# Two orders of TensorE's work in a two-layer trunk: modulation tiles in the state-space loop, and the banks of the expert gather

### What is the reference?

```python
cond = jax.nn.silu(c)
for layer in range(DEPTH):                      # DEPTH = 2, D_MODEL = 1024, SEQ = 256
    mod = cond @ ada_w[layer] + ada_b[layer]    # 1024 x 6144 weights per layer
    sh_m, sc_m, g_m, sh_f, sc_f, g_f = jnp.split(mod, 6, axis=-1)
    h = _modulate(_rmsnorm(x, norm_mix_g[layer]), sh_m, sc_m)
    m = _attn_lru_mixer(h, ...) if layer % 2 == 0 else _s5_mixer(h, ...)
    x = x + g_m[:, None, :] * m
    h = _modulate(_rmsnorm(x, norm_ffn_g[layer]), sh_f, sc_f)
    x = x + g_f[:, None, :] * _hier_moe(h, ...)  # top-1 of 4 groups, top-2 of its 4 experts
return _rmsnorm(x, final_g)

# _s5_mixer: bu = u @ b (complex), h = scan(a, bu), y = c @ h + d * u,
#            zg = gelu(y) @ glu_w + glu_b, out = zg[:, :1024] * sigmoid(zg[:, 1024:])
```

### What does the change do?

In the state-space loop one modulation tile goes between the first and the second states, one between the second and the third, and rounds 1 to 6 hold one each, numbered one higher than before; rounds 0 and 7 hold none. The gather goes through banks 0 to 3 instead of 0 and 1, so that a block waits for the evacuation of the block four ahead of it; the waits that banks 2 and 3 need move from the turning of the weights to the gather's third block. The rare overflow path keeps two banks.

```diff
-                def hg_evac(k):
+                def hg_evac(k, at):
-                    return s.activation(hg[k], bank[0], ACT.Identity, scale=modA[:, n, k:k + 1],
+                    return s.activation(hg[k], bank[at], ACT.Identity, scale=modA[:, n, k:k + 1],
                                         bias=mod[:, L, SH_F, k:k + 1])
...
-                        hg_evac(k).then_inc(S("hg_act"), 1)
+                        hg_evac(k, k % 4).then_inc(S("hg_act"), 1)
...
-            def gather_block(k, narrow):
+            def gather_block(k, narrow, at):
...
-                    last = mm(bank[k % 2].rearrange("p (e n) -> p e n", n=P)[:, :, 0:n_s], xhat[:, b, k * P:(k + 1) * P],
+                    last = mm(bank[at].rearrange("p (e n) -> p e n", n=P)[:, :, 0:n_s], xhat[:, b, k * P:(k + 1) * P],
                               pick[:, b, :, 0:n_s], start=b == 0, stop=b == NB - 1)
...
                         for k in range(KD):
-                            if k >= 2:
-                                pe.wait_ge(S(("hg_act", "hg_dve")[k % 2]), 4 * gi + k // 2)
-                            gather_block(k, narrow).then_inc(S("gathered"), 1)
+                            if k == 2:
+                                pe.wait_ge(S("grow_ready"), 2 * L + 2)
+                                pe.wait_ge(S("y_act"), 1 + e0)
+                                pe.wait_ge(S("y_dve"), 1 + e0)
+                            if k >= 4:
+                                pe.wait_ge(S(("hg_act", "hg_dve")[k % 2]), 4 * gi + k // 2 - 1)
+                            gather_block(k, narrow, k % 4).then_inc(S("gathered"), 1)
...
             states(0)
+            ada(ADA_EARLY, ADA_EARLY + 1)
             states(1)
+            ada(ADA_EARLY + 1, ADA_EARLY + 2)
             for k in range(KD):
                 if k + 2 < KD:
                     states(k + 2)
-                ada(ADA_EARLY + k, ADA_EARLY + k + 1)
+                if 1 <= k < KD - 1:
+                    ada(ADA_EARLY + k + 1, ADA_EARLY + k + 2)
                 if k == 2:
```

More of the change, by code:

```diff
@@ L819, in ffn @@
                         act.wait_ge(pe_did, k + 1)
-                        hg_evac(k).then_inc(did, 1)
+                        hg_evac(k, 0).then_inc(did, 1)
                     act.wait_ge(pe_did, KD + 1)
@@ L1231, in ffn, with hg_evac @@
                 link(v.tensor_copy(kcur, krow[:, 0, :]))
-                def hg_evac(k):
-                    return v.tensor_scalar(hg[k], bank[1], modA[:, n, k:k + 1], mod[:, L, SH_F, k:k + 1], ALU.mult, ALU.add)
+                def hg_evac(k, at):
+                    return v.tensor_scalar(hg[k], bank[at], modA[:, n, k:k + 1], mod[:, L, SH_F, k:k + 1], ALU.mult, ALU.add)
                 pt = lambda m: pickT[:, 2 * m:2 * m + 2, :].rearrange("p e t -> p (e t)")
@@ L1253, in ffn @@
                         dve.wait_ge(S("gathered"), 8 * gi + k + 1)
-                        hg_evac(k).then_inc(S("hg_dve"), 1)
+                        hg_evac(k, k % 4).then_inc(S("hg_dve"), 1)
                     weighted(kcur)
@@ L1278, in ffn @@
                         dve.wait_ge(pe_did, k + 1)
-                        hg_evac(k).then_inc(did, 1)
+                        hg_evac(k, 1).then_inc(did, 1)
                     dve.wait_ge(pe_did, KD + 1)
@@ L1732, in gather @@
                         for k in range(KD):
-                            if k >= 2:
-                                pe.wait_ge(S(("hg_act", "hg_dve")[k % 2]), 4 * gi + k // 2)
-                            gather_block(k, narrow).then_inc(S("gathered"), 1)
+                            if k == 2:
[5 more added lines that the diff above has]
+                            gather_block(k, narrow, k % 4).then_inc(S("gathered"), 1)
                     def weights():
                         pe.wait_ge(S("weight_ready"), gi + 1)
-                        pe.wait_ge(S("grow_ready"), 2 * L + 2)
-                        pe.wait_ge(S("y_act"), 1 + e0)
-                        pe.wait_ge(S("y_dve"), 1 + e0)
                         turn_weights().then_inc(S("pt_ps"), 1)
@@ L1827, in overflow @@
                             pe.wait_ge((act_did, dve_did)[k % 2], k // 2 + k % 2)
-                        gather_block(k, False).then_inc(did, 1)
+                        gather_block(k, False, k % 2).then_inc(did, 1)
                     pe.wait_ge(dve_did, 1)
```

### What does the profiler show before the change?

One profiled execution on the slowest core, in us unless ns is written; L12 is line 12 of the kernel. 1 busy time (PEld: TensorE's weight loads), 2 busy tenths in 40 slices (PEclk: granted clock), 3 DMA queues, 4 the chain that ended last, 5 costly groups with the idle time before them and its releaser, 6 DMA issues.

```text
span 906.4 us, 12807 instructions
## 1 busy us (share of the span) xinstructions
PE 835.2 (92%) x5243; PEld 450.0 (50%) x5244; DVE 302.4 (33%) x694; ACT 200.5 (22%) x329; POOL 167.4 (18%) x258
## 2 busy tenths in 40 slices
PE   3799999989999998989599999789999899999994
PEld 1377644655464643644556544434444554654651
DVE  1537332571221500521799510521000311311304
ACT  2402332511311311312500110511001212212212
POOL 2301011398434344520032100010000000000000
PEclk9999999999999999999889999989999999999998
DMA  9999999679999999997997892206866299999992
GB/s 327 329 380 308 387 375 351 234 257 398 396 396 401 395 397 400 395 392 271 401 347 254 294 354 81 106 1 215 311 241 253 95 381 396 392 397 392 394 399 95
DMA packets 126289, 285.33 MB, mean 315 GB/s; under 512 B 7092, under 2 KB 8388, under 8 KB 125992
## 3 DMA queue, kind: packets, MB, share of 16 engines
q1 hardware_dynamic: 123552, 277.88, 83.2%
q0 software_dynamic: 1984, 5.21, 1.9%
q10 hardware_dynamic: 712, 1.67, 0.5%
HBM read 279.50 MB, written 5.24 MB: 314 GB/s over the span
## 4 chain that ended last, share of the span: by engine, by line
PE 79%; DVE 7%; DMA 7%; SPq 4%; issue 1%; ACT 1%; DVEq 0%; ACTq 0%
PE PS L1632 16%; PE PS L1651 12%; PE PS L1659 8%; PE PS L1675 7%; PE PS L1937 6%; PE PS L1635 6%; DMA ring<-in_moe_w 5%; PE PS L1401 4%; PE PS L1473 3%; PE PS L1590 3%; PE PS L1371 3%; SPq L341 2%; DMA ring<-in_ab_w_in 2%; PE PS L1456 2%; PE PS L1922 2%; DVE work L1225 2%
## 5 line engine op out<-in xcount | busy, mean ns | idle before, releaser
L1651 PE MATMUL PS<-ring,work 128*64 128x512 f32 (+1 forms) x512 | 128.6, 595 | 0.3 <-DMA ring<-in_moe_w 0.3
L1632 PE MATMUL PS<-ring,hT 128*64 128x256 f32 x896 | 110.1, 389 | 5.6 <-DMA ring<-in_moe_w 5.6
L1632 PE MATMUL PS<-ring,yg 128*64 128x256 f32 x896 | 107.0, 381 | 0.0
L1246 DVE TENSOR_TENSOR work<-work,PS 128x512 f32<-128x512 f32 x32 | 22.0, 687 | 195.6 <-PE PS L1632 147.5
L1632 PEld LDWEIGHTS PS<-ring,hT 128*64 128x64 f32 x896 | 63.1, 139 | 47.8 <-issue 11.4
L1632 PEld LDWEIGHTS PS<-ring,yg 128*64 128x64 f32 x896 | 65.0, 138 | 33.1 <-issue 1.3
L1659 PE MATMUL PS<-work,xhat 128*128 128x256 f32 (+1 forms) x256 | 74.6, 440 | 7.5 <-issue 6.9
L1651 PEld LDWEIGHTS PS<-ring,work 128*64 128x64 f32 (+1 forms) x512 | 42.9, 143 | 74.9 <-issue 71.4
L1250 DVE COPY yg<-PS 128x512 f32<-128x512 f32 x32 | 22.1, 692 | 145.3 <-PE PS L1651 145.3
L1675 PE MATMUL PS<-yg,grow 64*128 64x512 f32 (+1 forms) x256 | 68.0, 606 | 0.0
L1659 PEld LDWEIGHTS PS<-work,xhat 128*128 128x128 f32 x256 | 46.8, 198 | 37.9 <-issue 21.2
(11 more groups left out here) (359 smaller groups left out, 980.7 us busy)
## 6 DMA issues: line engine op xcount, KB each, us to landing
ring<-in_moe_w SPq DMA_DIRECT2D x96, 2048.0 KB, 17.8
ring<-in_ada_w SPq DMA_DIRECT2D x20, 2048.0 KB, 17.5
work<-in_ada_w SPq DMA_DIRECT2D x4, 2048.0 KB, 15.9
ring<-in_s_glu_w SPq DMA_DIRECT2D x4, 2048.0 KB, 17.0
ring<-in_ab_w_in SPq DMA_DIRECT2D x3, 2048.0 KB, 24.1
ring<-in_ab_w_out SPq DMA_DIRECT2D x2, 2048.0 KB, 20.9
rot_tables<-work POOLq DMA_DIRECT2D x16, 256.0 KB, 5.6
ring<-rot_tables SPq DMA_DIRECT2D x2, 2048.0 KB, 11.0
```

The lines of the kernel that those rows point to most:

```text
L1246: v.tensor_tensor(he[:, e % 2, :], he[:, e % 2, :], bank[1], ALU.mult).then_inc(S("he_ready"), 1)
L1632: last = mm(dst[64 * u:64 * u + 64, 0:256], hg[k][:, e * P:e * P + 64], w[:, k, 256 * u:256 * u + 256], start=k == 0, stop=k == KD - 1)
L1651: last = mm(dst, left[:, at:at + (64 if narrow else P)], w[:, c4, h * HALF:(h + 1) * HALF], start=c4 == 0, stop=c4 == KF - 1)
```

### How fast was the old version?

| | |
|---|---|
| time, median of 3 runs (lowest to highest) | 911.52 us (909.24 to 914.15) |
| the profiled execution's own time; its span | 908.18 us; 906.4 us |
| mean granted clock of TensorE | 0.973 |
| TensorE busy | 835.2 us, 92% of the span |
| VectorE, ScalarE, GpSimd busy | 302.4, 200.5, 167.4 us |
| moved from HBM | 279.50 MB |
| chain that ended last: TensorE, VectorE, DMA | 79%, 7%, 7% |
| state-space loop, first states to last outputs | 444.7 to 519.1 us |
| last VectorE operation ahead of the last outputs ends | 513.0 us |
| first rotation table issued | 427.7 us |
| tile 18 (and the five after it) issued from | 460.9 us |

### Faster or slower?

The kernel needs nearly the same time, 0.27% more.

The kernel after takes 911.87 us (median of 20 runs, 909.59 to 916.09), the kernel before 909.38 us (20 runs, 908.17 to 914.15). The ratio is 1.0027, with a 95% interval of 1.0018 to 1.0036: 2.5 us slower, with an interval of 1.6 to 3.3 us. The time lies inside the forecast range, but the direction was missed. The profiled executions differ by more (spans of 914.4 and 906.4 us), because the one of the kernel after was the slowest of its 20, at 916.09 us. So the traces serve for stretches, and the timed runs for totals.

The account below looks back on a forecast made before the run. TensorE was taken to bound the state-space loop, the weight stream most narrow gathers. Loop (-0.5 to +2 us) and gather (-1 us) summed to about -0.5 us, no change: 910.8 us, range 906.0 to 914.3.

Parts of the forecast that it names:

- the loop (-0.5 to +2 us): State-space loop: net share of the sum after tiles fill TensorE's gaps and tile 18 is waited for, -0.5 to +2 us.
- the gather (-1 us): Narrow gathers: four banks save 0.34 us each, about three of seven count, giving -1 us.
- The wait: State-space loop, second round: TensorE waits some 5 us for tile 18, asked for at about 461 us.
- The two gaps of 2.69 and 4.42 us: Before second and third states: two tiles fill 7.1 us of idle TensorE, giving back 3.6, up to 5 us, later.
- Tile 18 would land at about 466 us: DMA queue: tile 18 lands behind six 2.1 MB transfers, 12.6 MB ending at about 460 us at 398 GB/s.
- Round one would end at 471 to 473 us: State-space loop: round one ends at 471 to 473 us instead of 469.5, with one 1.9 us tile less to come.
- The forecast's own way to slower: State-space loop: tile 18's wait drops the clock for a round, VectorE's chain slips, +3 us, 914.5 us; slower had chance 0.06.
- TensorE would run at half clock: State-space loop: after the some 5 us wait for tile 18, TensorE runs at half clock, 3.64 us a tile against 1.92.
- Four banks would save 0.34 us: Narrow gather: the next 24 matmuls take 5.76 us instead of 6.10, saving 0.34 us per gather.
- about three of the seven gathers would count: Narrow gathers: about three of seven shorten the kernel; in the others it runs on the weight stream.
- Most of what the gathers save would be waited for elsewhere: Other narrow gathers: time saved is waited for at the end, behind a weight transfer of 19.34 us.

### Why the change made it slower, and the prediction was wrong

The kernel's time was forecast as unchanged (910.8 us from 911.5), as a sum of the loop (-0.5 to +2 us) and the gather (-1 us). The stated sum of about -0.5 us would be 911.0. It became 2.5 us slower, as +4.7 us of the loop and -2.2 us of the gather, each measured alone. The wait and the faster gather had been forecast. The loop's term was wrong in both of its parts: the filled gaps give back less than was counted, and the wait is longer. That the time still lies inside the forecast range is in part luck: the gather gave 1.2 us more than forecast, against the loop's error, and the forecast was counted from 911.5 us (3 runs), where 20 runs gave 909.38.

**The main cause: TensorE is sent to a modulation tile that has not landed.** A modulation tile is 2 MB of weights that the state-space loop multiplies; number 18 is the third of the loop's eight, and is sent behind six other transfers of the same size (two rotation tables, tiles 16 and 17, and two units of the GLU weights). In each of the loop's eight rounds TensorE computes states, VectorE works on them, and TensorE turns them into outputs. With only the order of the tiles changed, TensorE stands 6.79 us in front of tile 18 (6.61 us in the whole change), and the kernel takes 4.7 us more. With the six last tiles put back into their old rounds, and the first two left in the early gaps, that wait is gone: in the traces the loop is 4.5 us shorter for it (81.71 to 77.24 us), and in the timed runs 3.1 of the 4.7 us are gone. The timed figure is the rougher one: it is 1.5 us between the medians, and the two intervals touch.

- *The two gaps of 2.69 and 4.42 us ahead of the second and third states would be filled by two tiles, and two tiles less later would give back 3.6 to 5 us, as TensorE never waits from 455 us on.* This step failed. The two waits for VectorE shrank to 0.59 and 1.69 us, but with tile 18 not asked for early the loop was only 0.6 us shorter than before (77.24 against 77.83 us). Its first 25 us held 7.11 us of idle time before, and hold 7.03 us then, 2.52 + 2.79 us of it waits for VectorE in rounds zero and one. VectorE's chain of products, scans and turning back takes 7.9 us a round, and in the kernel before it never waited for TensorE from 446.1 us until 481 us, as its first products of each round (457.51, 465.36, 473.24 us) show. So both engines were without slack there, and TensorE's work taken out of these rounds became waiting for VectorE. In the whole change 5.08 us of idle time are left besides the waits for tile 18 and for ScalarE (12.21 - 6.61 - 0.52), so that 2.0 of the 7.11 us were gained.
- *Tile 18 would land at about 466 us and be waited for some 5 us in round one.* The wait came and was undersized: 6.61 us. Tile 18 lands 40.6 us after the first rotation table is issued (429.09 to 469.7), and the same 40.6 us with only the loop changed (426.94 to 467.5), where the forecast had 38.3. Tiles 16 and 17 were late for the same sum: they landed 18.9 and 24.3 us after the table, where the forecast had about 17.3 and 22.3, and were waited for 0.18 and 1.71 us. Nothing older was in the queue (0 GB/s from 426 to 430 us). The forecast divided the bytes ahead of the tile by a mean rate of 398 GB/s, but the queue moves 389 GB/s here, and by 470 us it has moved 15.6 MB (389 GB/s x 40 us) where the seven transfers are 14.7. The likely reason, which no run separates, is that tile 19, queued behind it, shares the engines before the last part of tile 18 is in. The Trainium skill, "DMA: Bandwidth & Descriptors", section "Queues, rings and completion order", says that each DMA engine takes descriptors in ring order and that a transfer is spread over up to 16 such rings. The trace agrees as far as it shows: sent ahead of the two GLU units, tile 18 landed 9.1 us after it was sent instead of 19.6. And in the kernel after it was sent 10.9 us earlier than in the kernel before (449.97 against 460.85 us), as its slot was free earlier, but landed 40.6 us after the first rotation table against 41.4: the earlier slot brought 0.8 us.
- *Round one would end at 471 to 473 us where it ended at 469.5.* It ends at 476.7, or, counted from the first states, 30.1 us after them instead of 24.8: 5.3 us later, with one tile of 1.9 us fewer to come. That leaves 3.4 us; a wait of 0.52 us for ScalarE, near the end, is new as well. The loop as a whole is 4.2 us longer in this trace (82.07 us against 77.83), of a forecast of at most 2 us. The forecast's own way to slower had this shape (+3 us, 914.5 us, just above its range of 906.0 to 914.3), and slower was given 6 chances in 100.
- *TensorE would run at half clock (1.2 GHz) behind the wait.* Right: tile 18 takes 3.64 us. But before the change the clock was at 1.2 GHz here too: 3.64 us for tile 16 behind the gap of 4.42 us. So the cold tile only moved, and is not what separates the two; the kernel after even runs the second and third states at full clock (1.19 us each, where they took 2.09), and its loop is 4.2 us longer for 5.1 us of additional idle time (12.21 against 7.11), as 0.9 us less is spent working. The Trainium skill, "TensorE: Matmul & The Clock Gate", section "HAM oscillation — how this bites in real kernels", describes this pattern, matmuls that run throttled behind each long wait for DMA. In this case it costs one tile 1.7 us (3.64 against 1.92) in either kernel, behind a wait for VectorE before and for DMA after.
- *Four banks would save 0.34 us for each narrow gather and about 1 us in all.* The direction was right and the size was not: 0.92 us each (8.10 to 7.17 us) and 2.2 us in all. The 0.34 came from holding the last 24 records (6.10 us) against the first 8 (1.92 us), but the piece of the first 8 already held part of the same waiting. Undisturbed, the gather's 32 records take 7.1 us, 1.78 for 8. That about three of the seven gathers would count fits the total (2.2 / 0.92 = 2.4).
- *Most of what the gathers save would be waited for elsewhere.* Right: about 6.4 us are saved and 2.2 arrive.

What stays open: why the kernel with the two early tiles in the gaps and the other six in their old rounds still times 1.6 us above the kernel before (ratio 1.0018, barely clear of nothing), though its loop is 0.6 us shorter in the trace. Its 12 executions fall into two groups some 4 us apart, and the traced one is of the shorter group.

### What carries over to other kernels?

Before work is moved forward into a gap, list for each of its inputs when it lands, by the bytes ahead of it in the queue, and not for the moved piece alone: everything behind it in the program asks one step earlier too. Here the two tiles that were moved were nearly in time, and the third one, behind six transfers of the queue, cost the gain and more. Look also at whether the other engine of the loop has slack, and not only at whether this one waits: here VectorE had none in the first rounds (7.9 us of work in each), and filling TensorE's gaps, with no tile asked for early, only moved its waits by a round (7.11 us of idle time became 7.03).

A matmul piece's time in the chain of waits includes the small stalls inside it (1.92 us for 8 records of the gather, 1.78 without stalls), so it is no stall-free yardstick; compare with the engine's own undisturbed pace.

### What did the runs show of the hardware?

With the queue saturated and more queued behind it, a transfer landed 40.6 us after the first of seven was sent, 2.3 us later than the forecast worked out from the bytes ahead of it and a rate of 398 GB/s. A transfer of 2 MB took 8.2 or 9.1 us from issue to landing with one transfer still in flight ahead of it, and 19.6 or 19.7 us with three ahead. In one order of work the clock behind a short wait was not the same in every execution: in the whole change tile 17 took 1.92 us behind a wait of 1.71 us, and with only the order of the tiles changed 3.38 us behind 1.98 us. Behind the waits of 4.06, 4.42, 6.61 and 6.79 us the next tile took 3.6 us each time.
